# A different order inside the head pairs of a hybrid decoder layer: k groups ahead of q groups, u in a bank of its own, evictions ahead of casts, a square root in advance, sample products later, and one of the last gate weights in another place

## The chip, the cores and the metric

The kernel runs on one Trainium2 chip, on 8 of its cores at once. Each core does its own share of the rows and none waits for another. The time is the device time of one execution in microseconds (us), and the slowest core sets it.

## The reference

One step of a single-layer decoder. A pooling branch and a retention branch are merged by sigmoid gates, and a gated MLP with a short causal convolution follows. There are four prompt sequences of 2048 rows, and 128 sample sequences of 8 rows that come with states of their own. Cut to what matters (sizes: model width 2048, 8 heads with q and k of 128 and v of 256, MLP width 5632):

```python
def layer(x, pos, pool_buf, ret_state, conv_buf, ...):
    h = rmsnorm(x, g_pre_mix)
    u_pool, q, k, v, g_ret, g_a, g_r = jnp.split(h @ w_in, ...)
    pool_ext = jnp.concatenate([pool_buf, u_pool], axis=1)
    a = pool_mix(pool_ext, pos, w_pool, pool_scale)      # window means of u, 4 widths
    q = rotary(q, pos)
    k = rotary(k, pos) * (DK ** -0.5)
    o, R = retention(q, k, v, ret_state)
    o = normalise(o) * gn_gain                           # per row and head
    r = silu(g_ret) * o
    m = sigmoid(g_a) * a + sigmoid(g_r) * r
    x1 = x + rmsnorm(m @ w_out, g_post_mix)
    up = rmsnorm(x1, g_pre_ffn) @ w_up
    c = causal_dwconv(concat([conv_buf, up]), conv_w, conv_b)
    y = x1 + rmsnorm((gelu(gate(c)) * val(c)) @ w_down, g_post_ffn)
    return y, last 15 rows of pool_ext, R, last 2 rows of up

def retention(q, k, v, state0):                          # in chunks of 128 rows, head by head
    s = (q @ k.T) * dmask                                # scores with decay
    o = s @ v + (q @ R) * xi
    R = R * g_c + (k * zeta).T @ v                       # the state for the next chunk
```

## The kernel before

Each core has 1024 prompt rows (half a sequence), the 2 rows ahead of them, and 16 sample sequences of 8 rows, 128 rows in all. In the list `LOOP` they are ten row tiles: tile 0 is the sample, tile 1 holds the 2 context rows, tiles 2 to 9 are the prompt, 128 rows each. The text counts tiles in this way. The phases follow one another: a first part with the rows that come before (0 to about 143 us), four head pairs (two heads of q, k and v each, about 210 us a pair, 143 to 986 us), the out-projection (986 to 1131), the up-projection with convolution and gelu (to 1857) and the down-projection.

Every engine runs a program written out by hand. Engines wait for each other by semaphores, and each counted event has a name, such as `("tr", hp, n)`, "the transposes of tile n of pair hp are done". In the head pairs all engines walk the same list of steps, which `hp_steps()` makes, and each takes from it what is its own, in the order of the list. So the list sets at which place every engine does what, and a step moved in it is moved on all of them.

The steps, with their lines on the matmul engine (PE): `Q` is the product of one of four q and k parts (f = 0, 1 are q, 2, 3 are k) with a group c of columns, in two halves of 8 matmuls (L527); the group's result is rotated by VectorE (DVE) straight out of PSUM (L1166 to L1174). `U` is the same for the pooling branch (L553), copied out by ScalarE (ACT, L849 to L858). `va` and `vb` are the halves of a v tile (L539), copied by ACT (L840). `tr` transposes k of a tile (L574), which ACT scales (L871); `sc` is the scores (L582), masked by DVE (L1198); `o` is the heads and the new term of the state (L593, L595, L602), after which DVE updates the state (L1206), takes the statistics (L1094) and, once ACT has the square root (`sd`, L822), the reciprocal scales (L1108, L1110); ACT casts the state (L877) and normalises the heads (`nm`, L831). `ot` transposes the normalised heads (L615), and ACT evicts them (L886). `tr`, `sc` and `ot` share one PSUM bank, number 3. `g` are the gate products (L658), `a` the pooling products (L672).

The sample has 16 states per head, in steps between the others: SyncE (SP) loads a state (`arena<-sr`), ACT casts it (`cast`, L892), DVE masks k and updates the state (`seq`, L1218, L1224), PE multiplies (L643), and `qR` multiplies q with four of the cast states (L633). `so` stands for the statistics of the sample's heads. `R` (L564) makes the pair's first prompt state.

GpSimd (POOL) asks for the weights in an order of its own: `gates(hp, i)` loads one of 12 gate weights of a pair into one of six slots (L1389), and `load_wo(kc)` one of 16 pieces of the out-projection weights (L1417). Each waits until what lay there is used up:

```python
else:
    w.wait_ge(p_g, (3, (kc - 4) // 3, (kc - 4) % 3, 2))
```

In the out-projection, tile 1, the one with two rows (t = 0 in that loop), is multiplied first (L698), then eight prompt tiles and the sample (L711); after t = 2 PE transposes the two rows' result (L683), which ACT and DVE have by then normalised. For this the two rows are first put in order by four small copies (`yc`, L1575). They stand on SP behind the loads of x for the first tiles (`load_bx`, L1564) and of a gain (L1571), which wait until the last m is done. DVE's `evict_ctx` (L1264) then frees the banks of L683, which PE needs next in the second half of t = 3.

Of the kernel before, what the change touches and what calls it, by code (L numbers as in the profile page):

```python
# [99 lines left out]
def hp_steps():  # L100
# [3 lines left out]

    def sample(k):
        for _ in range(k):
            if cast[0] in (5, 9, 13) or cast[0] == 16 and ("qR", 3) not in steps:
                steps.append(("qR", (cast[0] - 1) // 4 - (cast[0] < 16)))
            if cast[0] < 16:
                steps.append(("cast", cast[0]))  # L110
                cast[0] += 1
            if seq[0] < 16 and cast[0] > min(seq[0] + 2, 15):
                steps.append(("seq", seq[0]))
                seq[0] += 1
                if seq[0] == 16:
                    steps.append(("so", 0))
                    ended.append(len(steps))
# [8 lines left out]
    steps.extend([("va", 0), ("vb", 0), ("tr", 0), ("R", 0), ("sc", 0)])  # L126
    group("Q", (0, 0), 0)
    steps.append(("sv", 0))
    group("U", (0, 0), 1)
    group("Q", (2, 0), 1)  # L130
    group("Q", (1, 0), 0)
    group("U", (1, 0), 1)
    group("Q", (3, 0), 1)
    between = {1: ("Q", (0, 1)), 2: ("Q", (2, 1)), 3: ("Q", (1, 1)), 4: ("Q", (3, 1)), 5: ("U", (0, 1)), 6: ("U", (0, 2)),
               7: ("U", (1, 1)), 8: ("U", (1, 2))}
    for n in range(1, 10):
        steps.append(("va", n))
        steps.append(("tr", n))
        if n >= 2:
            steps.append(("o", n - 1))  # L140
        if n >= 5:
            sample(1)
        steps.append(("vb", n))
        steps.append(("sc", n))
        if n >= 2:
            steps.append(("sd", n - 1))
            steps.append(("nm", n - 1))
        if n in between:
            group(*between[n], 1)
            if n >= 5:  # L150
                sample(1)
            if n >= 2:
                steps.append(("ot", n - 1))
        if n == 8:
            steps.extend([("sd", 0), ("nm", 0), ("z", (0, 0))])
        if n == 9:
            steps.append(("z", (0, 1)))
    assert seq[0] == 16 and ended[0] < steps.index(("sd", 0))
    tail = {1: [("ot", 0), ("o", 9), ("z", (0, 2))], 2: [("sd", 9), ("nm", 9), ("ot", 8), ("z", (0, 3)), ("z", (0, 4))],
            3: [("z", (1, 0))], 4: [("ot", 9), ("z", (1, 1))], 5: [("z", (1, 2))], 6: [("z", (1, 3))],  # L160
            7: [("z", (1, 4))]}
    k = 0
# [15 lines left out]
GROUP_BANK = {}  # L178
for _step, _n in HP_STEPS:
    if _step in ("Q", "U"):  # L180
        GROUP_BANK[_step, _n] = 2 * (len(GROUP_BANK) % 2) if len(GROUP_BANK) < 10 else 0
# [28 lines left out]
def build_program():  # L210
# [42 lines left out]
    with es:  # L253
# [123 lines left out]
        G = [V("G", 4096, BF16, "p (k n) -> p k n", boff=4096 * i, k=16) for i in range(6)]  # L377
        WO = V("WO", 65536, BF16, "p (k n) -> p k n", k=16)
# [56 lines left out]
        def xsrc(ti):  # L435
            if ti == SMP:
                return xs
            return xall[(7 + ti) * 128:(8 + ti) * 128, :]

# [7 lines left out]
        def tensor_program(e, w):  # L447
# [67 lines left out]
            for hp in range(4):  # L515
                for step, n in HP_STEPS:
# [60 lines left out]
                    elif step == "sc":  # L577
                        c0, c1 = cols_of(ti)
                        w.wait_ge(v_rot, (hp, 3, col_group(ti)))
# [69 lines left out]
                    elif step == "g":  # L649
# [7 lines left out]
                        for kc in range(16):  # L657
                            ins = e.matmul(ps[:, bank * 512:bank * 512 + c1 - c0], lhsT=G[i % 6][:, kc, :],  # L658
# [102 lines left out]
        def scalar_program(e, w):  # L761
# [73 lines left out]
            for hp in range(4):  # L835
                for step, n in HP_STEPS:
# [27 lines left out]
                    elif step == "tr":  # L864
# [5 lines left out]
                        for h in range(2):  # L870
                            e.activation(out=dst[:, h, :], in_=pv[:, h, :], func=AF.Copy,  # L871
                                         scale=zeta[:, is_smp(n), 2 * hp + h:2 * hp + h + 1]).then_inc(
                                a_kpp.h, a_kpp.up((hp, n)))
                    elif step == "o":
# [509 lines left out]
        def gpsimd_program(e, w):  # L1384
            def gates(hp, i):
# [3 lines left out]
                e.dma_start(out=flat(G[i % 6]), in_=wg_in[hp, i]).then_inc(d_g[i % 6].h, d_g[i % 6].up((hp, i), 16))  # L1389

            def load_qk(hp, h):
                w.wait_ge(p_q, (hp - 1, 3, 1)) if hp else w.wait_ge(p_k, (0, 6))
# [13 lines left out]
            def load_wo(kc):  # L1406
                if kc < 4:
                    w.wait_ge(p_q, (3, 3, 1))
# [6 lines left out]
                else:  # L1415
                    w.wait_ge(p_g, (3, (kc - 4) // 3, (kc - 4) % 3, 2))
# [55 lines left out]
            for kc in range(10, 16):  # L1472
# [330 lines left out]
```

## Time and profile before

| | |
|---|---|
| median of 3 runs | 2163.89 us (2160.38 to 2364.94) |
| the profiled execution | 2162.56 us |
| its span on the slowest core (core 7) | 2161.0 us |
| spans of the 8 cores | 2152.0 to 2161.0 us |
| busy on core 7: PE | 2088.3 us (97%) |
| busy on core 7: DVE, ACT, POOL | 988.2 us (46%), 784.3 us (36%), 104.7 us (5%) |
| PE busy in pairs 0 to 3 (143 to 986 us, 843 us) | 809.2 us |
| PE busy in the out-projection (986 to 1131 us, 145 us) | 140.8 us |

A span is the time from the first to the last instruction on a core; the executed time is a little longer. An engine is busy while an instruction of it runs. Busy times are averages over all of the phases; the wait that matters at a place is read from the timeline there. "L12" is line 12 of the kernel before.

### The profile page before, as it was taken

To read this page: it belongs to the slowest core of one execution; us is meant where nothing else is said; L and a number is where in the kernel's file an instruction comes from. 1 tells how busy PE (TensorE), PEld (TensorE's weight loads), DVE (VectorE), ACT (ScalarE), POOL (GpSimd) and SP (SyncE) were. 2 spreads that over 40 slices of the span, in tenths; PEclk is the share of its full clock that TensorE was granted. 3 is DMA by queue.
4 is the path that set the end of the run, shared out by engine and by line. 5 is a ranking of instruction groups with operands and counts; after the bars stand their busy time and mean duration, and the time that the engine had idled before them with its cause. 6 is when DMAs were issued, how large, how long until landed. Compare 5 with 4: busy or idle time off the path is not lost.

```text
span 2161.0 us, 32862 instructions; the slowest of 8 cores (2152.0 to 2161.0 us)
## 1 busy us (share of the span) xinstructions
PE 2088.3 (97%) x12304; PEld 1159.7 (54%) x12304; DVE 988.2 (46%) x1777; ACT 784.3 (36%) x1599; POOL 104.7 (5%) x200
## 2 busy tenths in 40 slices
PE   5999899999999999999999999999999999999998
PEld 3455566556555655564445666666666665444443
DVE  3666534662466346733555545555555543000023
ACT  2753511351145114412335555555555553000010
POOL 1000000000000000100000000000000001001000
PEclk9999999999999999999999999999999999999999
DMA  9962673166327623756756334343433336927287
GB/s 158 224 163 71 134 128 77 61 147 115 69 83 146 104 64 100 141 101 155 209 172 121 75 60 77 59 79 59 76 62 70 67 65 128 172 65 136 56 259 270
DMA packets 99552, 247.42 MB, mean 114 GB/s; under 512 B 27306, under 2 KB 61610, under 8 KB 85810
## 3 DMA queue, kind: packets, MB, share of 16 engines
q0 software_dynamic: 28736, 133.18, 36.2%
q1 hardware_dynamic: 68068, 102.70, 15.0%
q10 hardware_dynamic: 2592, 9.44, 1.1%
q8 instruction: 101, 1.65, 0.3%
q14 instruction: 55, 0.45, 0.1%
HBM read 327.83 MB, written 46.35 MB: 173 GB/s over the span
## 4 chain that ended last, share of the span: by engine, by line
PE 88%; DVE 5%; DMA 3%; issue 2%; ACT 1%; DVEq 0%; SPq 0%; POOL 0%; ACTq 0%; POOLq 0%
PE ps L732 31%; PE ps L658 16%; PE ps L748 16%; PE ps L711 6%; PE ps L527 5%; PE ps L539 4%; PE ps L506 2%; PE ps L481 2%; DMA arena<-sr 1%; DMA arena<-wk 1%; PE ps L553 1%; PE ps L672 1%; DVE arena L1094 1%; PE ps L564 1%; PE ps L469 1%
## 5 line engine op out<-in xcount | busy, mean ns | idle before, releaser
L732 PE MATMUL ps<-arena 128*128 128x384 bf16 (+1 forms) x4224 | 687.9, 326 | 1.3 <-DMA arena<-arena 1.3
L732 PEld LDWEIGHTS ps<-arena 128*128 128x128 bf16 x4224 | 413.2, 98 | 275.9 <-issue 1.7
L658 PE MATMUL ps<-arena 128*128 128x384 bf16 (+1 forms) x2304 | 379.6, 326 | 0.0
L748 PE MATMUL ps<-arena 128*128 128x512 bf16 x1584 | 342.2, 379 | 0.4 <-DVE arena L1356 0.4
L658 PEld LDWEIGHTS ps<-arena 128*128 128x128 bf16 x2304 | 224.8, 98 | 147.7
L748 PEld LDWEIGHTS ps<-arena 128*128 128x128 bf16 x1584 | 154.9, 98 | 187.4 <-issue 0.8
L1311 DVE SCALAR_TENSOR_TENSOR arena<-arena 128x1184 f32<-128x1184 f32 x88 | 127.7, 1451 | 267.2 <-ACT arena L979 256.6
L906 ACT ACTIVATE arena<-ps 128x386 f32<-128x386 f32 x144 | 70.5, 492 | 282.7 <-PE ps L658 243.5
L539 PE MATMUL ps<-arena 128*128 128x512 bf16 x640 | 152.0, 382 | 0.0
L527 PE MATMUL ps<-arena 128*128 128x384 bf16 (+2 forms) x768 | 140.8, 335 | 1.2 <-DVE arena L1174 0.9
L1314 DVE SCALAR_TENSOR_TENSOR arena<-arena 128x1184 f32<-128x1184 f32 x88 | 127.7, 1451 | 9.5 <-DVE arena L1311 0.5
L994 ACT ACTIVATE arena<-ps 128x512 bf16<-128x512 f32 x36 | 21.5, 597 | 299.0 <-PE ps L748 297.3
L711 PE MATMUL ps<-arena 128*128 128x512 bf16 x576 | 125.9, 382 | 0.0
L1356 DVE TENSOR_TENSOR arena<-ps,arena 128x512 f32<-128x512 f32 x27 | 18.7, 692 | 233.7 <-ACT arena L994 225.9
L527 PEld LDWEIGHTS ps<-arena 128*128 128x128 bf16 x768 | 73.4, 98 | 53.7 <-issue 3.9
L539 PEld LDWEIGHTS ps<-arena 128*128 128x128 bf16 x640 | 61.4, 98 | 61.1 <-issue 1.4
L711 PEld LDWEIGHTS ps<-arena 128*128 128x128 bf16 x576 | 56.5, 98 | 68.9 <-issue 2.1
L964 ACT COPY arena<-ps 128x386 f32<-128x386 f32 x88 | 42.6, 484 | 99.9 <-PE ps L732 98.1
L1330 DVE TENSOR_TENSOR arena<-arena 128x1024 bf16<-128x1024 f32 x44 | 53.9, 1226 | 43.2 <-ACT arena L943 43.2
L972 ACT COPY arena<-ps 128x256 f32<-128x256 f32 x88 | 32.9, 374 | 110.7 <-PE ps L732 110.7
L553 PE MATMUL ps<-arena 128*128 128x384 bf16 (+1 forms) x384 | 70.0, 329 | 2.5 <-DVE arena L1174 2.5
L943 ACT ACTIVATE arena<-arena 128x1184 f32<-128x1184 f32 x44 | 52.4, 1190 | 46.2 <-DVE arena L1316 43.0
(145 smaller groups left out, 1914.0 us busy)
## 6 DMA issues: line engine op xcount, KB each, us to landing
arena<-wup POOLq DMA_DIRECT2D x44, 1024.0 KB, 7.8
arena<-wg POOLq DMA_DIRECT2D x48, 512.0 KB, 8.8
arena<-wdn POOLq DMA_DIRECT2D x44, 512.0 KB, 8.0
arena<-xall SPq DMA_DIRECT2D x17, 1024.0 KB, 6.2
arena<-sr SPq DMA_DIRECT2D x64, 256.0 KB, 3.6
nr_s<-arena SPq DMA_DIRECT2D x64, 256.0 KB, 2.2
x1d<-arena SPq DMA_DIRECT2D x9, 1024.0 KB, 3.9
arena<-x1d SPq DMA_DIRECT2D x9, 1024.0 KB, 10.2
```

Of the source, the lines that this page charges most:

```text
L527: ins = e.matmul(ps[:, bank * 512:bank * 512 + c1 - c0], lhsT=QK[:, kc, f * 128:(f + 1) * 128], rhs=hT[:, kc, c0:c1], start=(kc == 0), sto ...
L539: ins = e.matmul(PSf(bank), lhsT=hT[:, kc, ti * 128:(ti + 1) * 128], rhs=Vw[:, kc, :], start=(kc == 0), stop=(kc == 15))
L553: ins = e.matmul(ps[:, bank * 512:bank * 512 + c1 - c0], lhsT=Uw[:, kc, cc * 128:(cc + 1) * 128], rhs=hT[:, kc, c0:c1], start=(kc == 0), s ...
L658: ins = e.matmul(ps[:, bank * 512:bank * 512 + c1 - c0], lhsT=G[i % 6][:, kc, :], rhs=hT[:, kc, 126 + c0:126 + c1], start=(kc == 0), stop= ...
L711: ins = e.matmul(ps[0:nr, (base + nb) * 512:(base + nb + 1) * 512], lhsT=mT[:, kc, c0:c1], rhs=WO[:, kc, nb * 512:(nb + 1) * 512], start=( ...
L732: ins = e.matmul(ps[:, bank * 512:bank * 512 + c1 - c0], lhsT=wb[:, kc, hf * 128:(hf + 1) * 128], rhs=h2T[:, kc, c0:c1], start=(kc == 0), ...
L748: ins = e.matmul(PSf(bank), lhsT=actT[:, kc, 128 * t:128 * t + 128], rhs=DS[down_slot(pc)][:, kc % 4, :], start=(kc == 0), stop=(kc == NJ ...
L906: e.activation(out=(sret, sgr, sga)[wh][:, c0:c1], in_=ps[:, bank * 512:bank * 512 + c1 - c0], func=AF.Sigmoid).then_inc(a_sg.h, a_sg.up(( ...
L943: e.activation(out=cv[(2 * j + 1) % 3], in_=cv[(2 * j + 1) % 3], func=AF.Gelu_apprx_tanh).then_inc(a_gl.h, a_gl.up(j))
L1311: e.scalar_tensor_tensor(out=cc, in0=uu[:, 1:1185], scalar=convtab[:, jidx, 1:2], in1=cc, op0=ALU.mult, op1=ALU.add).then_inc(v_cv.h, v_cv ...
L1314: e.scalar_tensor_tensor(out=cc, in0=uu[:, 0:1184], scalar=convtab[:, jidx, 0:1], in1=cc, op0=ALU.mult, op1=ALU.add).then_inc(v_cv.h, v_cv ...
L1330: e.tensor_tensor(out=actT[:, j, 0:1024], in0=gg[:, 0:1024], in1=vv[:, 0:1024], op=ALU.mult).then_inc(v_cv.h, v_cv.up())
```

## The change

1. In the list of steps, k groups (f = 2, 3) come ahead of q groups (f = 0, 1), in the head of a pair and between the tiles, where the k groups of the second column group now follow tiles 1 and 2 and the q groups tiles 3 and 4. The scores wait for q's rotation too.
2. The first two `U` groups of a pair write PSUM bank 5 (`FIRST_BANKS`); before, they took banks 0 and 2 in turn with the q and k groups.
3. A new step `root` on ACT, behind the scores of tile 0, takes a square root of a constant.
4. Between the tiles from 5 on, the update of a sample state (`seq`) comes first, then `ot`, then the next `cast`; before, the cast came ahead of `ot`. In the head of a pair an update follows its cast one cast later than before.
5. The last `qR` of a pair moves from tile 7 to behind the heads of tile 8, and the last window sum `z` comes one gate earlier.
6. The last gate weights, (3, 11), go into the space of k (`GX`), which is free by then. So the piece kc = 15 of the out-projection weights can take slot 5 of the gates earlier; it is asked for first, and then 10 to 14. Two waits of weight loads name q's second part now, as the groups have changed places.

```diff
+    def sweep():
+        if cast[0] in (5, 9, 13):
+            steps.append(("qR", (cast[0] - 1) // 4 - 1))
+        if seq[0] == 15:
+            steps.append(("qR", 3))
+
+    def mask_cast():
+        if cast[0] < 16:
+            steps.append(("cast", cast[0]))
+            cast[0] += 1
+
+    def update(lag):
+        if seq[0] < 16 and cast[0] >= min(seq[0] + lag, 16):
+            steps.append(("seq", seq[0]))
+            seq[0] += 1
...
     def sample(k):
         for _ in range(k):
-            if cast[0] in (5, 9, 13) or cast[0] == 16 and ("qR", 3) not in steps:
-                steps.append(("qR", (cast[0] - 1) // 4 - (cast[0] < 16)))
...
+            if seq[0] < 16:
+                sweep()
+            mask_cast()
+            update(3)
...
-    steps.extend([("va", 0), ("vb", 0), ("tr", 0), ("R", 0), ("sc", 0)])
+    steps.extend([("va", 0), ("vb", 0), ("tr", 0), ("R", 0), ("sc", 0), ("root", 0)])
     group("Q", (0, 0), 0)
     steps.append(("sv", 0))
+    group("Q", (2, 0), 1)
     group("U", (0, 0), 1)
-    group("Q", (2, 0), 1)
+    group("Q", (3, 0), 1)
     group("Q", (1, 0), 0)
     group("U", (1, 0), 1)
-    group("Q", (3, 0), 1)
-    between = {1: ("Q", (0, 1)), 2: ("Q", (2, 1)), 3: ("Q", (1, 1)), 4: ("Q", (3, 1)), 5: ("U", (0, 1)), 6: ("U", (0, 2)),
+    between = {1: ("Q", (2, 1)), 2: ("Q", (3, 1)), 3: ("Q", (0, 1)), 4: ("Q", (1, 1)), 5: ("U", (0, 1)), 6: ("U", (0, 2)),
...
             if n >= 5:
-                sample(1)
+                if seq[0] < 16:
+                    sweep()
+                update(2)
             if n >= 2:
                 steps.append(("ot", n - 1))
+            if n >= 5:
+                mask_cast()
...
+FIRST_BANKS = (0, 2, 0, 2, 0, 2, 5, 0, 2, 5)
...
-        GROUP_BANK[_step, _n] = 2 * (len(GROUP_BANK) % 2) if len(GROUP_BANK) < 10 else 0
+        GROUP_BANK[_step, _n] = FIRST_BANKS[len(GROUP_BANK)] if len(GROUP_BANK) < 10 else 0
...
+        GX = V("kT", 4096, BF16, "p (k n) -> p k n", k=16)
...
                     elif step == "sc":
                         c0, c1 = cols_of(ti)
+                        w.wait_ge(v_rot, (hp, 1, col_group(ti)))
                         w.wait_ge(v_rot, (hp, 3, col_group(ti)))
...
+                    elif step == "root":
+                        w.wait_own(a_gn)
+                        e.activation(out=stat[:, 36:37], in_=epsd[:, 0, 0:1], func=AF.Sqrt, scale=1.0, bias=0.0).then_inc(
+                            a_gn.h, a_gn.up())
...
             def load_wo(kc):
                 if kc < 4:
-                    w.wait_ge(p_q, (3, 3, 1))
+                    w.wait_ge(p_q, (3, 1, 1))
...
-                    w.wait_ge(p_g, (3, (kc - 4) // 3, (kc - 4) % 3, 2))
+                    i = kc - 4 if kc < 15 else 5
+                    w.wait_ge(p_g, (3, i // 3, i % 3, 2))
...
-            for kc in range(10, 16):
+            for kc in (15, 10, 11, 12, 13, 14):
                 load_wo(kc)
```

In the order of instructions, four places show it. The first is PE in the head of pair 0, from the first group after the scores of tile 0 (x16 is a whole group, x8 a half; 386 and 512 columns are q and k, 401 columns are u; the 256 columns are products of the sample). Before:

```order
L527 MATMUL ps<-arena 128x386 x16
L624 MATMUL ps<-arena 128x256 x2
L553 MATMUL ps<-arena 128x401 x16
L527 MATMUL ps<-arena 128x512 x16
L527 MATMUL ps<-arena 128x386 x16
L553 MATMUL ps<-arena 128x401 x8
L643 MATMUL ps<-arena 128x256 x2
L553 MATMUL ps<-arena 128x401 x8
L527 MATMUL ps<-arena 128x512 x8
L643 MATMUL ps<-arena 128x256 x2
L527 MATMUL ps<-arena 128x512 x8
```

The same place after the change, where q and k are L548, u is L574 and the sample L646 and L665:

```order
L548 MATMUL ps<-arena 128x386 x16
L646 MATMUL ps<-arena 128x256 x2
L548 MATMUL ps<-arena 128x512 x16
L574 MATMUL ps<-arena 128x401 x16
L548 MATMUL ps<-arena 128x512 x8
L665 MATMUL ps<-arena 128x256 x2
L548 MATMUL ps<-arena 128x512 x8
L548 MATMUL ps<-arena 128x386 x16
L574 MATMUL ps<-arena 128x401 x8
L665 MATMUL ps<-arena 128x256 x2
L574 MATMUL ps<-arena 128x401 x8
```

The last group ahead of tile 1 was k's second part and is now u; k's second part has moved two groups forward.

The second place is ACT between tiles 5 and 6, with the semaphores that are waited for (`d_st` is the load of a state, `p_u` a u group, `p_att` a product of the attention). Before:

```order
L892 CAST arena<-arena 128x512 [waits d_st4]
L849 CAST arena<-ps 128x384 [waits p_u]
L892 CAST arena<-arena 128x512 [waits d_st0]
L886 COPY arena<-ps 128x4x128 [waits p_att]
L871 ACTIVATE arena<-ps,arena 128x128 [waits p_att]
```

After, with the cast on L918, the copy of u on L871, the eviction on L912 and the scaled k on L893:

```order
L918 CAST arena<-arena 128x512 [waits d_st4]
L871 CAST arena<-ps 128x384 [waits p_u]
L912 COPY arena<-ps 128x4x128 [waits p_att]
L918 CAST arena<-arena 128x512 [waits d_st0]
L893 ACTIVATE arena<-ps,arena 128x128 [waits p_att]
```

The second cast, which waits for a state, stood ahead of the eviction and now stands behind it.

The third place is GpSimd at the end of pair 3, where it asks for the last weights (`wg` gates, `wo` out-projection, `wup` up-projection). Before:

```order
L1417 DMA arena<-wo 128x2048 [waits v_z,p_att,d_np]
L1417 DMA arena<-wo 128x2048
L1389 DMA arena<-wg 128x2048 [waits p_g] x2
L1417 DMA arena<-wo 128x2048 [waits p_g] x6
L1478 DMA arena<-wup 128x4096 [waits v_m]
```

After:

```order
L1446 DMA arena<-wo 128x2048 [waits v_z,p_att,d_np]
L1446 DMA arena<-wo 128x2048
L1417 DMA arena<-wg 128x2048 [waits p_g] x2
L1446 DMA arena<-wo 128x2048
L1446 DMA arena<-wo 128x2048 [waits p_g] x5
L1507 DMA arena<-wup 128x4096 [waits v_m]
```

Of the six last pieces, one needs no wait of its own any more, and the last of them waits for a gate that is one earlier.

The fourth place is PE in tile 7 and the start of tile 8, where the 32-row products are the last `qR` (L633 before, L655 after). Before:

```order
L633 MATMUL ps<-arena 32x256 x8
L643 MATMUL ps<-arena 128x256 x2
L615 MATMUL ps<-arena 128x128 x4
L539 MATMUL ps<-arena 128x512 x8
L574 MATMUL ps<-arena 128x128 x2
L593 MATMUL ps<-arena 128x256
L595 MATMUL ps<-arena 128x256
L593 MATMUL ps<-arena 128x256
L595 MATMUL ps<-arena 128x256
L602 MATMUL ps<-arena 128x256 x2
```

After:

```order
L665 MATMUL ps<-arena 128x256 x2
L637 MATMUL ps<-arena 128x128 x4
L560 MATMUL ps<-arena 128x512 x8
L595 MATMUL ps<-arena 128x128 x2
L615 MATMUL ps<-arena 128x256
L617 MATMUL ps<-arena 128x256
L615 MATMUL ps<-arena 128x256
L617 MATMUL ps<-arena 128x256
L624 MATMUL ps<-arena 128x256 x2
L655 MATMUL ps<-arena 32x256 x8
```

The product has moved behind half a v tile, a transpose, the heads and the new term of the state.

## Rows read from the trace of the kernel before

**Rows 1.** Spans and mean granted clock of two cores.

```profile
core 2: 2159.3 us, clock 0.997
...
core 7: 2161.0 us, clock 0.995
```

**Rows 2.** Waits of PE, core 7, 140 to 1040 us: total, times, longest.

```profile
PE ps L574 <- DVE arena L1174: 9.6, 8, 1.5
PE ps L615 <- ACT arena L831: 8.8, 6, 2.1
PE ps L574 <- ACT arena L886: 7.5, 8, 1.8
...
PE ps L553 <- DVE arena L1174: 2.5, 4, 0.6
```

**Rows 3.** Timeline, head of pair 1, core 7: start, duration, [idle before <-releaser].

```profile
384.61 1.53 PE L553 MATMUL ps<-arena 128*128 128x401 bf16 x8 [0.64 <-DVE arena L1174]
...
394.64 0.27 PE L574 MATMUL ps<-arena 128*128 128x128 bf16 x2 [1.52 <-DVE arena L1174]
```

**Rows 4.** Timeline of pair 1, tiles 1 and 2, core 7.

```profile
404.62 1.28 ACT L822 ACT_TABLE_LOAD   x1
...
407.98 0.23 PE L615 MATMUL ps<-arena 2*128 2x2 bf16 x4 [0.69 <-DVE arena L1224]
```

**Rows 5.** Timeline of pair 1, tiles 5 to 7, three engines of core 7.

```profile
433.26 0.62 ACT L892 CAST arena<-arena 128x512 bf16<-128x512 f32 x1 [0.67 <-DMA arena<-sr]
...
434.51 0.27 PE L574 MATMUL ps<-arena 128*128 128x128 bf16 x2 [0.32 <-ACT arena L886]
...
436.53 0.62 ACT L877 CAST arena<-arena 128x512 bf16<-128x512 f32 x1 [1.03 <-DVE arena L1206]
...
438.06 0.20 ACT L822 ACTIVATE arena<-arena 128x2 f32<-128x2 f32 x1
...
438.88 0.15 DVE L1108 RECIPROCAL arena<-arena 128x2 f32<-128x2 f32 x1
```

**Rows 6.** Timeline of pair 1, tiles 7 and 8, core 7.

```profile
448.85 1.02 ACT L831 ACTIVATE arena<-ps,arena 128x256 bf16<-128x256 f32 x2 [1.14 <-DVE arena L1110]
...
450.52 0.40 PE L633 MATMUL ps<-arena 128*32 128x256 bf16 x8 [0.74 <-ACT arena L892]
...
460.38 0.38 PE L615 MATMUL ps<-arena 128*128 128x128 bf16 x4 [1.76 <-ACT arena L831]
```

**Rows 7.** Timeline of the out-projection's start, core 7 (SPq: SP's queue).

```profile
986.36 0.53 POOL L1417 DMA_DIRECT2D arena<-wo  x1 [7.28 <-PE ps L672]
...
990.44 1.22 SPq L1564 DMA_DIRECT2D arena<-xall  x1
...
994.29 0.60 PE L698 MATMUL ps<-arena 128*2 128x512 bf16 x4 [4.16 <-DMA arena<-wo]
...
1007.36 1.91 ACT L927 ACTIVATE arena<-arena 2x2048 bf16<-2x2048 f32 x1 [11.62 <-DMA arena<-arena]
...
1024.24 10.96 PE L711 MATMUL ps<-arena 128*128 128x512 bf16 x50
...
1029.68 0.18 DVE L1264 COPY arena<-ps 128x32 bf16<-128x32 bf16 x1
```

**Rows 8.** DMA issues, core 7, 340 to 480 us: count, KB each, us to landing.

```profile
arena<-sr SPq DMA_DIRECT2D x16, 256.0 KB, 3.5
...
arena<-masks SPq DMA_DIRECT2D x1, 256.0 KB, 14.3
```

**Rows 9.** DMA issues, core 7, 985 to 1012 us.

```profile
arena<-xall SPq DMA_DIRECT2D x1, 1024.0 KB, 16.0
```

**Rows 10.** Waits of PE, core 2, 140 to 1040 us.

```profile
PE ps L574 <- ACT arena L886: 5.0, 8, 1.9
...
PE ps L698 <- DMA arena<-wo: 2.5, 1, 2.5
PE ps L683 <- DVE arena L1285: 1.0, 1, 1.0
```

More of the change, by code:

```diff
@@ L103, in hp_steps @@
     cast, seq, ended = [0], [0], []
+    def sweep():
[11 more added lines that the diff above has]
+            seq[0] += 1
+            if seq[0] == 16:
+                steps.append(("so", 0))
+                ended.append(len(steps))
     def sample(k):
         for _ in range(k):
-            if cast[0] in (5, 9, 13) or cast[0] == 16 and ("qR", 3) not in steps:
-                steps.append(("qR", (cast[0] - 1) // 4 - (cast[0] < 16)))
[L109 to L117, printed above, removed]
+            if seq[0] < 16:
+                sweep()
+            mask_cast()
+            update(3)
     def group(kind, n, inside):
@@ L159, in hp_steps @@
     tail = {1: [("ot", 0), ("o", 9), ("z", (0, 2))], 2: [("sd", 9), ("nm", 9), ("ot", 8), ("z", (0, 3)), ("z", (0, 4))],
-            3: [("z", (1, 0))], 4: [("ot", 9), ("z", (1, 1))], 5: [("z", (1, 2))], 6: [("z", (1, 3))],
-            7: [("z", (1, 4))]}
+            3: [("z", (1, 0))], 4: [("ot", 9), ("z", (1, 1))], 5: [("z", (1, 2))],
+            6: [("z", (1, 3)), ("z", (1, 4))]}
     k = 0
@@ L438, in xsrc, with gate_slot @@
             return xall[(7 + ti) * 128:(8 + ti) * 128, :]
+        def gate_slot(hp, i):
+            return GX if (hp, i) == (3, 11) else G[i % 6]
         def is_smp(n):
@@ L657, in tensor_program @@
                         for kc in range(16):
-                            ins = e.matmul(ps[:, bank * 512:bank * 512 + c1 - c0], lhsT=G[i % 6][:, kc, :],
+                            ins = e.matmul(ps[:, bank * 512:bank * 512 + c1 - c0], lhsT=gate_slot(hp, i)[:, kc, :],
                                            rhs=hT[:, kc, 126 + c0:126 + c1], start=(kc == 0), stop=(kc == 15))
@@ L1388, in gates @@
                               (hp - 1, (i + 6) // 3, (i + 6) % 3, 2))
-                e.dma_start(out=flat(G[i % 6]), in_=wg_in[hp, i]).then_inc(d_g[i % 6].h, d_g[i % 6].up((hp, i), 16))
+                if (hp, i) == (3, 11):
+                    w.wait_ge(p_att, ("kv", 3, 9))
+                e.dma_start(out=flat(gate_slot(hp, i)), in_=wg_in[hp, i]).then_inc(d_g[i % 6].h, d_g[i % 6].up((hp, i), 16))
             def load_qk(hp, h):
-                w.wait_ge(p_q, (hp - 1, 3, 1)) if hp else w.wait_ge(p_k, (0, 6))
+                w.wait_ge(p_q, (hp - 1, 1, 1)) if hp else w.wait_ge(p_k, (0, 6))
                 e.dma_start(out=flat(QK)[:, h * 4096:(h + 1) * 4096], in_=wqk_in[hp, h]).then_inc(
```

## The prediction

> **What bounds the kernel now.** I read the cores first, then the waits of the matmul engine (PE), then the timeline around each of those waits. The time is that of the slowest core, and PE has work nearly all the time, so only PE's own gaps can be given back. [rows 1] show core 7 at 2161.0 us and core 2 close behind at 2159.3. [rows 2] list the larger sums of what PE waits for on core 7 in the part that is changed; the smaller ones stand in the timelines. The head pairs hold 9.6 + 2.5 us behind rotations on VectorE (DVE), 8.8 behind the normalised heads and 0.7 more at the first of them [rows 4], 7.5 behind evictions of transposed heads on ScalarE (ACT) and four times 0.74, 3.0, behind casts of sample states [rows 6]; the out-projection holds 4.2 behind its last weight piece [rows 7]. That is 36.3 us, 1.7% of the span, and no edit reaches other gaps. A change of 2% (43 us) is about what a measurement of this kernel can tell from none, so even a complete success stays below it.
>
> **k ahead of q, and u in a bank of its own.** The two waits of [rows 3] are of one kind: a matmul stands right behind a group whose rotation DVE has not finished. The u group waits 0.64 us for a bank that a k group's rotation still reads, and the transpose of tile 1 waits 1.52 us beyond half a v tile for k's rotation. The 9.6 us are eight such waits: in each of four pairs 1.52 us at tile 1 and, by what is left, about 0.87 at tile 5. In the new order a q group and a u group stand between k's last group and tile 1, and at tile 5 two q groups; u writes bank 5, which nobody reads until head outputs of tile 1. New is that the scores wait for q's rotation. Behind that wait would stand all of PE, but the scores have a whole v tile ahead of them where the transpose had half: another 8 matmuls of 512 columns, 1.7 us at the pace of the 50 in 10.96 us of [rows 7], plus heads and sample products. That covers 1.52 and 0.87. DVE's work is the same, k's rotation is only done earlier. The u groups' copies on ACT come some 3.5 us later in the head; GpSimd waits for the last u group alone, which stays. Between 0 and 12.1 us; I take all 12.1.
>
> **The early root.** In pairs 1 to 3 the first square root of the pair makes ACT load a table, 1.28 us, in the middle of the chain that ends at the transposed heads of tile 1, and PE waits 0.69 us there, which the trace puts down to the sums that DVE starts only then [rows 4]. With the table loaded while the pair's first groups run, the chain ends 1.28 us sooner, which is 0.59 to spare. Its new place delays one cast, whose result is used two groups later. Three times 0.69 is 2.1 us, and pair 0, which has no wait there, gains nothing.
>
> **Eviction ahead of the cast.** ACT takes its instructions in order. In the first two of [rows 5] the cast waits 0.67 us for a load of a sample state, the eviction of the transposed heads stands behind it, and the next transpose, which needs that PSUM bank, waits 0.32 us on PE. The 7.5 us are eight waits of this kind. With the eviction first, all go, if the cast does not then hold what follows it. Behind it stand the scaled k, the cast of R, the next cast, the v copy and the square root, and then the heads that PE waits for one tile later; the other three of [rows 5] show the room in that chain: ACT idles 1.03 us before the cast of R, which waits for DVE anyway, and the square root is done at 438.26 where DVE comes for it at 438.88, 0.6 us more. So PE sees a cast only when it blocks ACT for over about 1.6 us, and the longest of the eight waits is 1.8 us [rows 2] with 0.5 us of it the cast itself. I take 7.5, between 0 and 7.5.
>
> **Sample products later.** PE waits 0.74 us for the last sample cast in tile 7 [rows 6], 3.0 us in four pairs. The product moves behind the heads of tile 8 and no longer waits. What is late next is the transposed heads of tile 7: the normalisation runs 1.02 us from 448.85 and PE comes to them about 0.1 us before it can go on, 0.5 us in four pairs. The statistics of the sample do not in fact move on DVE: before and after they stand between the last state update and the mask of tile 8, ahead of the scales for which PE waits 1.76 us at 460.38. Only the product's own 0.4 us of PE work, which now falls into that wait, makes it shorter. Of 8.8 + 0.7 - 2.1 = 7.4 us there go four times 0.4, about 1.5. For this part 3.0 - 0.5 + 1.5 = 4.0, between 3.0 and 10.4 if the statistics did get out of the way.
>
> **The last weights.** The last piece of the out-projection weights is asked for at 986.36, after the last gate, and PE waits 4.16 us for it [rows 7]. Now the last one to be asked for is a gate earlier, the 7.28 us that GpSimd idles ahead of that row; with the same 7.9 us from issue to use it is there before PE comes to it. So the 4.16 go. But the next thing to be late is the row tile with two rows: its result is put in order by four small copies, which land at 1007.36 whatever PE does, because SyncE has put 1 MB of x ahead of them at 990.44, and that lands 16.0 us after its issue [rows 9]. This x is asked for when the last product m is ready, and that time is not moved against the rest by the new loads. From the landing DVE needs until 1029.86 to free the bank that PE uses at 1024.24 + 32 of its matmuls = 1031.2. PE can come only 1.3 us earlier before it waits there, plus what the copies land earlier because the weight piece no longer shares the DMA engines. Core 2 waits there already, 1.0 us, and 2.5 for the weights [rows 10]. The piece was asked for 4 us ahead of x and had part of the way to itself, so I take about 1 us on core 7 and half of it on core 2, whose piece comes sooner: 2.3 us on core 7 and 0.5 on core 2, between 0 and 4.2. The Trainium skill (Trainium Kernel Development and Optimization, Key Constraints) says that DMAs issued from SP, ACT and POOL all run on the same 16 engines and interleave. By that alone piece and x share the engines evenly from 990.44 to 994.29, x would land 1.9 us sooner, an estimate, and core 2 would gain 1.9 us instead of 0.5. The rows do not settle which.
>
> **The sum.** Core 7: 12.1 + 2.1 + 7.5 + 4.0 + 2.3 = 28.0 us, so 2133.0. Core 2 has the same except 5.0 us behind evictions [rows 10] and 0.5 at the end: 12.1 + 2.1 + 5.0 + 4.0 + 0.5 = 23.7, so 2135.6, and it becomes the slowest core. The profiled execution took 2162.56 us, 1.6 more than its span, and lies 1.3 below the median of 2163.89. So 2135.6 + 1.6 = 2137.2: **2137 us**, a gain of 1.2%.
>
> **Rivals.** (1) The end of the out-projection is freed in full, or the statistics do get out of the way of tile 8's scales. Then up to 3 us at the end and up to 6 in the pairs come on top: 2130. For it speaks that the weight piece and x share the engines; against it that DVE's order is unchanged around the statistics. (2) The waits on ACT only move: the casts, now behind the evictions, hold the next tile's heads, and 7.5 + 3.0 us come back as waits for normalised heads. Then 28.0 - 10.5 = 17.5 on core 7, 2143.5 + 1.6 = 2145. For it speaks that ACT takes instructions in order and these casts wait for a DMA in [rows 5]; against it the 1.6 us of room. (3) Slower than before: the state loads land late enough that the casts block ACT for long. They are asked for when a state has been updated, and land 3.5 us later, but another 256 KB load of SyncE in the same stretch took 14.3 [rows 8]. Each us beyond the room of 1.6 is paid at two casts of each of four pairs, eight times. From 3.5 + 1.6 + 25/8, about 8.2 us, the gain is used up; at 14.3 it is 8 x 9.2 = 74 us lost against 25 gained, 2162.56 + 49, about 2211. Against it: nothing in the change issues these loads in another order, and no eviction behind such a cast makes PE wait over 1.8 us now [rows 2]. (4) The change does not do what it says because something takes the place of k's rotation: a score waits for q's. It would need the wait to be over the 1.7 us of the second half of v; each us is paid four times, and 12.1 us would fall to some 6: 2143, close to (2) and counted with it.
>
> **How the numbers follow.** Forecast 0.60, (1) 0.18, (2) with (4) 0.18, (3) 0.04. The range takes in (1) with its full return, 36.3 us on core 7 and some 33 on core 2, so 2128, and (2) with the 1.3 us by which the median lies above the profiled execution and a little noise, 2148. Faster by over 2% would need 2120.6, more than all the gaps on the list: 0.02. Slower by over 2% needs (3) at its worst: 0.03. The rest is 0.95.
>
> **What would show it.** In the profile after: no wait of PE for a rotation at tiles 1 and 5 or at u; no table load between the v copy and the first square root of a pair; casts that wait for the state load behind the evictions and no wait of the transposes at tiles 6 and 7; a small wait at tile 7's transposed heads and about 1.4 us at tile 8's; no wait for weights, but one at the transposes of the two-row tile or in the third row tile behind it. The prediction is wrong if waits for normalised heads add up to over 8 us, if scores wait, or if the out-projection waits nowhere.

## The result and the profile after

The changed kernel takes 2133.86 us (median of 4 runs, lowest 2132.99) against 2162.41 before in the same comparison. The ratio is 0.9869, with a 95% interval of 0.9856 to 0.9882. The forecast was 2137. All ratios here leave out runs in which the cores of a die ran disturbed, some tens to hundreds of us longer; a median can hold such runs, so the ratio counts where the two differ.

The spans of three cores (before: [rows 1]):

```profile
core 2: 2124.2 us, clock 0.996
core 3: 2131.5 us, clock 0.995
...
core 7: 2129.4 us, clock 0.996
```

Core 7 has 31.6 us less and core 2 has 35.1 less. The slowest core is now core 3, followed by core 4 with 2131.1, and not core 2. The waits of PE on core 7, 140 to 1040 us (total, times, longest; before: [rows 2]):

```profile
PE ps L637 <- ACT arena L853: 6.2, 5, 1.7
PE ps L705 <- DVE arena L1311: 4.6, 1, 4.6
PE ps L548 <- DVE arena L1200: 0.9, 1, 0.9
PE ps L637 <- issue: 0.3, 1, 0.3
PE ps L637 <- DVE arena L1250: 0.2, 1, 0.2
```

The waits for rotations at the transposes and at u, the waits behind evictions, at the sample products and for weights are gone. What is left of the heads (L637) is 6.7 us in all. New is one wait of 4.6 us at L705, the transposes of the two-row tile in the out-projection.

The head of pair 1 (timeline of core 7; before: [rows 3, 4]). L574 is now u, L560 v, L595 the transposes of k, L637 those of the heads, L844 the square root and L898 the new one in advance:

```profile
378.56 1.53 PE L574 MATMUL ps<-arena 128*128 128x401 bf16 x8
...
381.51 1.89 PE L560 MATMUL ps<-arena 128*128 128x512 bf16 x8
383.24 0.27 PE L595 MATMUL ps<-arena 128*128 128x128 bf16 x2
...
395.83 0.25 PE L637 MATMUL ps<-arena 2*128 2x2 bf16 x4
...
364.97 1.28 ACT L898 ACT_TABLE_LOAD   x1
...
392.62 0.59 ACT L862 CAST arena<-ps 128x512 bf16<-128x512 f32 x1
393.14 0.20 ACT L844 ACTIVATE arena<-arena 2x2 f32<-2x2 f32 x1
```

Nothing waits, and the table load stands 28 us ahead of the square root. Tiles 7 and 8 of the same pair (ACT, DVE and PE; before: [rows 5, 6]):

```profile
427.78 0.62 ACT L912 COPY arena<-ps 128x512 bf16<-128x512 bf16 x1
430.06 0.62 ACT L918 CAST arena<-arena 128x512 bf16<-128x512 f32 x1 [1.66 <-DMA arena<-sr]
...
432.43 0.62 ACT L918 CAST arena<-arena 128x512 bf16<-128x512 f32 x1 [0.71 <-DMA arena<-sr]
...
433.74 0.17 DVE L1134 RECIPROCAL arena<-arena 128x2 f32<-128x2 f32 x1 [0.30 <-ACT arena L844]
...
435.53 0.38 PE L637 MATMUL ps<-arena 128*128 128x128 bf16 x4 [0.52 <-ACT arena L853]
...
444.82 0.38 PE L637 MATMUL ps<-arena 128*128 128x128 bf16 x4 [1.32 <-ACT arena L853]
```

The eviction runs ahead of the cast, and the casts still wait for states, 1.66 and 0.71 us. Here they use up the room of 1.6 us: DVE waits for the square root, and PE waits 0.52 us at the end of tile 7. In the other three pairs of this core it waits 0.28, 0.16 and 0.12 us there, and on core 2 0.12 us in all four. A gap of 0.12 us is too short for the list of waits; the rows show it between the end of one product, 840.26 + 0.38, and the start of the next (pair 3):

```profile
840.26 0.38 PE L665 MATMUL ps<-arena 128*128 128x256 bf16 x2
840.76 0.38 PE L637 MATMUL ps<-arena 128*128 128x128 bf16 x4
```

At the end of tile 8, where PE transposes the heads of tile 7, 1.32 us are left in each pair but one, where it is 1.7.

The start of the out-projection (SP, ACT, DVE and PE; before: [rows 7]). L1593 is the load of x, L1604 the four small copies, L1308 DVE's reading of a tile's banks:

```profile
957.88 0.42 SPq L1593 DMA_DIRECT2D arena<-xall  x1
...
958.71 2.81 SPq L1604 DMA_DIRECT2D arena<-arena  x4
...
975.37 1.91 ACT L953 ACTIVATE arena<-arena 2x2048 bf16<-2x2048 f32 x1 [16.74 <-DMA arena<-arena]
...
987.72 2.29 DVE L1308 TENSOR_TENSOR arena<-ps,arena 128x2048 f32<-128x2048 f32 x1
...
990.16 0.56 PE L705 MATMUL ps<-arena 2*128 2x2 bf16 x16 [4.65 <-DVE arena L1311]
```

PE is ready for the two-row tile 4.65 us before it can go on. The bank it needs holds tile t = 1, and DVE reads that at 987.72, behind its whole chain for the two rows, which began when the copies had landed. So from the landing at 975.37 to the free bank at 990.01 it is 14.64 us whatever PE does. The copies were issued behind x, and x takes no less time than the 16.0 us before ([rows 9]), here among the DMA issues of 953 to 980 us:

```profile
arena<-xall SPq DMA_DIRECT2D x1, 1024.0 KB, 17.3
```

The clock pays too. Three stretches of core 7 after (us, busy of each engine, PEclk, DMA share, GB/s):

```profile
960.00:984.00 24.00, 24.00 (x113) 10.88 (x111) 4.69 (x3) 4.93 (x5) 0.53 (x1) 1.00 0.74 178
987.70:994.50 6.80, 4.34 (x26) 1.88 (x27) 4.71 (x3) 1.75 (x1) 0.00 (x0) 0.50 0.67 240
995.00:1005.00 10.00, 10.00 (x48) 4.53 (x47) 7.32 (x6) 4.22 (x6) 0.00 (x0) 1.00 0.76 118
```

From 987.7 to 994.5 the granted clock is 0.50, the lower of the two levels (1.2 instead of 2.4 GHz); PE idles from 985.5 to 990.2. It works 4.34 us of the stretch, and half of these, about 2 us, is lost on top of the wait. Before, the wait for weights was followed by 3.4 us at 0.50.

Summed by phase, from the first and last PE rows of each in the timelines (us; mean over the 8 cores, then cores 0, 2 and 7):

```
                          mean    core 0   core 2   core 7
head pairs, before       841.4     839.2    843.4    843.9
head pairs, after        812.7     813.3    812.3    812.8
out-projection, before   133.1     131.9    134.4    134.3
out-projection, after    133.7     134.1    130.4    135.2
```

The whole gain comes from the pairs, 28.7 us in the mean. The out-projection gained nothing.

### The profile page after: what moved, and what is told of

The parts are those of the page before. It is cut to its first block, busy times and chain, and to the rows that moved or that the text cites. A ratio compares the mean times of both kernels' runs of the same rounds, so it can differ in the third digit from the quotient of the medians.

```text
span 2131.5 us, 32860 instructions; the slowest of 8 cores (2124.2 to 2131.5 us)
## 1 busy us (share of the span) xinstructions
PE 2084.3 (98%) x12304; PEld 1160.6 (54%) x12304; DVE 988.8 (46%) x1777; ACT 784.4 (37%) x1603; POOL 104.6 (5%) x200
## 4 chain that ended last, share of the span: by engine, by line
PE 94%; DMA 2%; DVE 2%; issue 1%; ACT 1%; DVEq 0%; POOL 0%; SPq 0%; ACTq 0%; POOLq 0%
PE ps L754 32%; PE ps L680 18%; PE ps L770 16%; PE ps L548 6%; PE ps L560 6%; PE ps L733 5%; PE ps L574 2%; PE ps L527 2%; PE ps L502 2%; DMA arena<-wk 1%; DMA arena<-arena 1%; PE ps L694 1%; PE ps L585 1%; PE ps L665 1%; PE ps L490 1%
## 5 line engine op out<-in xcount | busy, mean ns | idle before, releaser
L560 PE MATMUL ps<-arena 128*128 128x512 bf16 x640 | 150.4, 379 | 0.0
L548 PE MATMUL ps<-arena 128*128 128x384 bf16 (+2 forms) x768 | 140.8, 335 | 1.2 <-DVE arena L1200 0.9
L548 PEld LDWEIGHTS ps<-arena 128*128 128x128 bf16 x768 | 73.4, 98 | 53.2 <-issue 3.9
L560 PEld LDWEIGHTS ps<-arena 128*128 128x128 bf16 x640 | 61.1, 98 | 60.0
L574 PE MATMUL ps<-arena 128*128 128x384 bf16 (+1 forms) x384 | 70.0, 329 | 0.0
```

Source lines behind the costliest of these rows:

```text
L560: ins = e.matmul(PSf(bank), lhsT=hT[:, kc, ti * 128:(ti + 1) * 128], rhs=Vw[:, kc, :], start=(kc == 0), stop=(kc == 15))
```

## The experiments

The theory after the result: (a) the pairs gained by the waits that the list named, and each was worth some 0.16 us more than its idle time; (b) part 6 only moved its wait, because the small copies set the end. Means by phase as above, then the results:

```
kernel                   pairs  out-proj.  ratio to before (95%)
before                   841.4    133.1
changed                  812.7    133.7   0.9869 (0.9856 to 0.9882)
k_first                  828.5    133.3   0.9934 (0.9914 to 0.9953)
k_first_old_banks        834.9    133.5   0.9967 (0.9953 to 0.9982)
evict_first              834.4    133.7   0.9964 (0.9951 to 0.9977)
root_only                839.7    133.8   0.9989 (0.9976 to 1.0002)
weights_only             841.6    133.2   1.0000 (0.9988 to 1.0012)
weights_back             812.9    133.7   0.9865 (0.9844 to 0.9887)
yc_first                 813.0    129.9   0.9843 (0.9824 to 0.9862)
so_late                  808.1    133.2   0.9842 (0.9820 to 0.9865)
both                     808.2    129.7   0.9820 (0.9801 to 0.9839)
yc_ahead                 808.2    128.6   0.9818 (0.9803 to 0.9834)
yc_ahead_old_weights     808.8    131.8   0.9838 (0.9816 to 0.9859)
```

**Parts 1 and 2 alone**, on the kernel before (the groups between the tiles and the wait of the scores for q change with them, as in the change):

```diff
...
+    group("Q", (2, 0), 1)
     group("U", (0, 0), 1)
-    group("Q", (2, 0), 1)
+    group("Q", (3, 0), 1)
...
+FIRST_BANKS = (0, 2, 0, 2, 0, 2, 5, 0, 2, 5)
```

> The kernel before with only parts 1 and 2 of the change (k groups ahead of q groups, u in bank 5). Theory: the 12 waits for rotations go, and each costs PE more than the idle time that the profile lists, by about 0.16 us, since the idle time is counted from the end of a matmul whose next one would have started earlier: 12.1 + 12 x 0.16 = 14.0 us less from the first q group to the end of the pairs, time about 2148. Rival, the list of waits is the whole price: 12.1 us less, 2150. Rival, the scores wait for q instead: 6 us less or under, and waits on the scores' line.

Measured: 2148.74 us, pairs 12.9 us shorter in the mean. No score waits and no rotation is waited for. That lies between the 12.1 of the list and the 14.0 of the theory, and the run doesn't tell them apart: the evictions that it leaves as they were wait longer on core 0 (7.2 us against 4.2), and the pairs hold one stretch more at the lower clock. In the mean of the cores the idle time of the listed waits falls by 11.3 us, 1.6 less than the pairs.

**The same without the bank.**

```diff
-FIRST_BANKS = (0, 2, 0, 2, 0, 2, 5, 0, 2, 5)
+        GROUP_BANK[_step, _n] = 2 * (len(GROUP_BANK) % 2) if len(GROUP_BANK) < 10 else 0
```

> As the last one, but u takes banks 0 and 2 in turn as before. Theory: the new order alone takes u away from the bank that a rotation reads, so the bank of its own is worth nothing: the same time within 1 us. Rival: u's wait of 0.64 us in each pair stays, 4 x (0.64 + 0.16) = 3.2 us more than with bank 5.

The theory fell, and more than the rival says is lost: 6.4 us of the pairs, half of the part's gain. With two banks in turn PE comes back to a bank while DVE still rotates out of it, twice in each pair (core 7, pair 1; L527 is k's second part, L553 u):

```profile
379.05 1.89 PE L527 MATMUL ps<-arena 128*128 128x512 bf16 x8 [0.52 <-DVE arena L1175]
...
386.13 1.53 PE L553 MATMUL ps<-arena 128*128 128x401 bf16 x8 [0.63 <-DVE arena L1175]
```

The third bank is not u's comfort alone; it gives the rotations of k a group more of time.

**Evictions ahead of casts alone.**

```diff
             if n >= 5:
-                sample(1)
...
+                if seq[0] < 16 and cast[0] + (cast[0] < 16) > min(seq[0] + 2, 15):
+                    steps.append(("seq", seq[0]))
...
             if n >= 2:
                 steps.append(("ot", n - 1))
+            if n >= 5 and cast[0] < 16:
+                steps.append(("cast", cast[0]))
+                cast[0] += 1
```

> The kernel before with only the evictions of the transposed heads ahead of the casts between tiles 5 and 8. Theory: the eight waits of the transposes behind evictions go, on core 7 7.5 + 8 x 0.16 = 8.8 us, on core 0 4.2 + 1.3 = 5.5 us; the slowest core gains about 8, so 2154. Rival, the casts now hold the next tile's heads: waits for normalised heads grow by as much, and the time moves by 3 us or less.

Measured: 2155.04 us, pairs 7.0 us shorter in the mean. Before, these waits were 5.7 us in the mean of the 8 cores, from 4.0 to 8.7; with 8 x 0.16 more that is 7.0 (the lower clock is worth 0.4 us of the difference). Of cores 0, 2 and 7 none has a wait of the transposes behind an eviction left, and on core 2 alone waits for heads have grown, by 1.8 us. Rival (2) of the prediction, that the waits on ACT only move, is out as a rule and true in single places.

**The root alone.**

```diff
-    steps.extend([("va", 0), ("vb", 0), ("tr", 0), ("R", 0), ("sc", 0)])
+    steps.extend([("va", 0), ("vb", 0), ("tr", 0), ("R", 0), ("sc", 0), ("root", 0)])
```

> The kernel before with only part 3 of the change (a square root in advance). Theory: the wait of 0.69 us at the transposed heads of tile 1 goes in pairs 1 to 3, 3 x (0.69 + 0.16) = 2.6 us of the pairs on every core. Rival: the chain of tile 1 is bound by the sums on DVE, which the profile names, and nothing changes; or the early table load delays a cast and gives the wait back elsewhere, 0 to 1 us.

Measured: pairs 1.7 us shorter in the mean, and the time is not told apart from before (the interval reaches 1.0002). The listed waits for heads fall from 8.8 + 0.7 to 7.4 on cores 0 and 7, which are the 2.1 us. With the overlap that would be 2.6. What is missing is the clock: all eight cores have a stretch of 3.4 us at 0.50 in the pairs here (near 877 us), and the kernel before had four such stretches, which makes 0.85 us in the mean.

**Part 6 alone**, on the kernel before, and **all but part 6**, on the changed one (the space of the last gate weights goes with the line shown):

```diff
-            for kc in range(10, 16):
+            for kc in (15, 10, 11, 12, 13, 14):
```

> The kernel before with only part 6 of the change (last gate weights in k's space, piece 15 asked for first). Theory: the wait for weights goes on all cores and comes back at the transposes of the two-row tile, whose bank DVE frees about 14.7 us after the small copies land, and these land when x has landed: from the last gate product to the last product of the out-projection the mean over the cores moves by 1 us or less, and the time by 2 or less, 2160 to 2164. Rival, the part is worth its wait: 2.5 to 4 us less, 2158 to 2160.

> The changed kernel without part 6: the last gate weights in slot 5 again and piece 15 of the out-projection weights asked for last. Theory: the end of the out-projection's start is set by the small copies either way, so the wait for weights of 2 to 4 us comes back and the wait at the two-row transposes shrinks by as much: the out-projection's mean over the cores stays at 133 to 134 us and the time within 2 us of the changed kernel, 2132 to 2136. Rival, part 6 has given its 2 to 4 us and the pairs' change lost them: 2136 to 2138.

Both came out by the theory. The ratio of part 6 alone is 1.0000, and the changed kernel without it has the same mean out-projection, 133.7 us (2131.82 and 2133.38 us in the runs that its ratio counts). The wait changes its place, as core 7 shows with part 6 alone and then with all but part 6 (L687 and L702 are the two-row transposes, L717 the first product):

```profile
PE ps L687 <- DVE arena L1289: 4.8, 1, 4.8
```

```profile
PE ps L717 <- DMA arena<-wo: 2.5, 1, 2.5
...
PE ps L702 <- DVE arena L1308: 0.6, 1, 0.6
```

**Small copies ahead of x**, on the changed kernel:

```diff
-            load_bx(1)
             w.wait_ge(a_b, "yc")
...
+            load_bx(1)
```

> The changed kernel with SyncE's four small copies issued ahead of the load of x for the first prompt tile instead of behind it; nothing else differs. Theory: the copies land late because that 1 MB stands ahead of them, so they now land some 10 us after the last m or sooner, DVE's 14.7 us chain ends before PE comes (28.4 us after the last m), the wait of 1.4 to 4.6 us at the two-row transposes goes and with it the stretches at granted clock 0.5 there; the out-projection takes about 129 us on every core instead of 130.4 to 136.1, and the time is about 2127. Rival, the copies are late because all transfers of that stretch share the DMA engines: landing 15 to 18 us after m as now, no gain. Rival, x for the first prompt tile is then late: a new wait of 3 to 4 us in the next row tiles, 2133.

2130.45 us, half of the gain in time that was expected; the mean out-projection gains 3.8 us of 4.7. Times after the last m are counted here from SP's first issue behind it (957.07 on core 7 of the changed kernel). On cores 0, 2, 4 and 6 ACT starts on the copied rows 10.6 to 11.7 us after it and no wait is left (128.6 us); on the odd cores it starts after 15.0 to 15.8, and 1.4 to 2.1 us of waiting stay. Ahead of the copies now stands the load of the gain, and whether that holds them the last runs tell. Before this edit ACT started after 15.0 to 18.3 us. That x is asked for 3.5 us later harms nothing.

**Sample statistics later**, on the changed kernel:

```diff
-            if seq[0] == 16:
-                steps.append(("so", 0))
...
+        if n == 8:
+            steps.append(("so", 0))
         if n in between:
```

> The changed kernel with the statistics of the sample's heads moved behind the scales and the normalisation of tile 7 in the list of steps, where the change left them ahead of tile 8's mask. Theory: these 1.9 us on DVE are what the transposed heads of tile 7 wait for, 1.32 us in each of four pairs; all four go, 4 x (1.32 + 0.16) = 5.9 us, pairs 806.8 us in the mean and the time 2128. Rival, something else on ACT or DVE is as late (the last state update, the u copies): under 3 us. Rival, the sample's own heads come late at the first gate: the same waits at another line.

2130.02 us, pairs 4.6 us shorter in the mean and on core 5. The statistics were the cause; on that core no wait at the transposes of heads (L637) is left in the list:

```profile
PE ps L705 <- DVE arena L1311: 1.2, 1, 1.2
PE ps L548 <- DVE arena L1200: 0.9, 1, 0.9
PE ps L615 <- ACT arena L853: 0.5, 2, 0.3
```

The theory's sum should have been 6.3 us, as the wait of the last pair was 1.67 and not 1.32. Of the 1.7 us that are missing, 0.5 are at L615 and new (the heads' products behind a normalisation). Much of the rest is overlap that does not come back: at the old place the heads now start just as the bar before them ends (441.33 and 441.34 us on core 5).

> The changed kernel with the two edits of the runs before this one, small copies ahead of x and sample statistics behind tile 7's scales. Theory: they add, pairs about 807 us and out-projection about 129 us on every core: 2121 to 2122. Rival: with PE earlier at the end of the pairs the weights of the gates or of the out-projection come late and 2 us or more are lost again: 2124 or more.

With both edits 2124.37 us. The pairs add up (808.2); in the out-projection four cores still start on the copied rows about 15 us after m and wait 1.1 to 1.8 us, so the rival's number came out, though not for its reason: the gates and weights are in time.

**Copies ahead of both large loads**, with the statistics later, and **the same without part 6**:

```diff
+            w.wait_ge(a_b, "yc")
+            for nb in range(4):
+                e.dma_start(out=yc[0:2, nb * 512:(nb + 1) * 512], in_=yg[32 * nb:32 * nb + 2, 0:512]).then_inc(
...
             e.dma_start(out=GB, in_=gvec[0].partition_broadcast(128)).then_inc(d_gb.h, d_gb.up("mix", 16))
             load_bx(1)
-            w.wait_ge(a_b, "yc")
```

> The changed kernel with the small copies ahead of both large loads, of the gain as well as of x, and the sample statistics behind tile 7's scales. Theory: on the cores where the copies landed 15 us after the last m they stood behind the gain; now they land 4 to 8 us after it on all cores, no core waits at the two-row transposes, the out-projection is 128.6 us on every core, and the time about 2120. Rival: the gain is then late where DVE multiplies with it, and the wait at the two-row transposes stays at over 1 us: 2123 or more.

> The last kernel without part 6 of the change. Theory: with the copies out of the way the wait for the last weight piece is on the path, so part 6 is now worth its wait of 1.7 to 4.2 us, with 0.16 us for each wait and a stretch at granted clock 0.5 on some cores: the out-projection is 2 to 6 us longer, time 2123 to 2126. Rival: nothing changes, since the weights come in time once x and the gain are asked for later: 2120.

The first is the fastest kernel of this study: 2122.19 us, ratio 0.9818 against the change's 0.9869, and the intervals don't meet. Against the run with both edits the ratio does not tell it apart (0.9820), but the traces do. All cores start on the copies' rows 9.1 to 12.2 us after m, none waits at the two-row transposes, none falls to the lower clock there, and the out-projection is 128.6 us on seven cores and 129.0 on core 6, which waits 0.24 us for `evict_ctx`. Its start on core 7 (L1602 are the copies, L1604 the gain, L1593 x):

```profile
953.88 2.56 SPq L1602 DMA_DIRECT2D arena<-arena  x4
956.48 0.47 SPq L1604 DMA_DIRECT2D arena<-gvec  x1
956.99 0.41 SPq L1593 DMA_DIRECT2D arena<-xall  x1
...
962.78 1.91 ACT L953 ACTIVATE arena<-arena 2x2048 bf16<-2x2048 f32 x1 [8.97 <-DMA arena<-arena]
...
980.61 0.55 PE L705 MATMUL ps<-arena 2*128 2x2 bf16 x16
```

Without part 6 this kernel takes 3.2 us more in the out-projection and 2126.81 us in all. The ratios' intervals overlap, but the runs that they count do not (2126.17 to 2127.03 us against 2121.64 to 2123.63). So part 6 is worth its wait, but only once the copies are out of the way; in the change it is worth nothing.

## Why the prediction was right, and where it was wrong

The time (2133.86) lies in the range, 3 us under the forecast, and a gain of 1.3% is clear of an interval of 0.13% to either side; the 2% that the prediction takes for the limit of a measurement is too large. That the number came so near is in part luck. Two steps missed in opposite directions: on core 7 the pairs gained 31.1 us where 25.7 were foretold, and the out-projection lost 0.9 where 2.3 were to be gained. Core 2, by whose span the forecast was made, gained 35.1 us and not 23.7. Rival (1), 2130, is almost as near, but neither of its conditions came about in the change: the statistics got out of the way only in so_late, and the end was freed on all cores only with the copies ahead of both loads.

- **k ahead, own bank, 12.1 us:** shown. No rotation is waited for and the scores don't wait. That the new order without the bank would leave half of it was not in the working.
- **Early root, 2.1 us:** shown; 0.69 us in three pairs, and nothing in pair 0.
- **Eviction ahead of the cast, 7.5 us on core 7:** shown. The room of 1.6 us behind the casts was estimated well enough: it is used up clearly once in four pairs on core 7. The longest wait of this kind on any core is 1.06 us (core 1, pair 0), where two casts had waited 2.01 and 1.58 us for states.
- **Sample products later, 4.0 us:** shown to a tenth where it can be read. The heads at the end of tile 8 wait 1.32 us, for 1.76 - 0.4 = 1.36 foretold, and the statistics that did not move on DVE are the cause (so_late). The small wait foretold for every pair at the end of tile 7, about 0.1 us, is the 0.12 us there. No run has this part alone. The parts that ran alone gain 12.9, 7.0 and 1.7 of the 28.7 us; the 7.1 that are left, or about 5.6 without the stretches at the lower clock (an estimate, with 1.7 us for each), are more than the 4.0.
- **No edit reaches other gaps:** this does not hold. Before, a pooling product of pair 3 waits half a us for the last window sum (core 7):

```profile
PE ps L672 <- DVE arena L1143: 0.5, 1, 0.5
```

Part 5 moves that sum one gate earlier. The wait is still there with parts 1 and 2, 3 or 4 alone, and gone after the change.

- **The sum:** the term that was mis-sized is the price of a wait, which the prediction put at its idle time. Core 0 has no stretch at the lower clock in the pairs, before or after. Its listed waits there, without one at the first product that stays, fall from 29.3 us in 32 waits to 6.9 in 7, but its pairs get 25.9 us shorter, not 22.4. The 3.5 us over are about 0.14 us for each of 25 waits. The rows show why: a group of eight matmuls is drawn 1.89 us long, yet the next one starts 1.73 us after it when nothing is waited for (381.51 and 383.24, above). Idle time is counted from the end of the drawn bar, so a wait costs that overlap too, 0.16 us behind this bar. On core 7 the idle time falls by 25.9 us, 25 waits at 0.14 make 3.5, and a stretch of 3.4 us at granted 0.50 (at 881 us before) has gone, 1.7: together 31.1, which is what its pairs got shorter.
- **The last weights, +2.3 us on core 7 and +0.5 on core 2:** this step failed. Measured: 0.9 us lost on core 7, 4.0 gained on core 2, 0.5 lost in the mean. The limit itself was about where the prediction had it. Before, PE comes to its banks 1.3 us after `evict_ctx` has freed them, and 1.8 us after DVE has read the bank of t = 1. That read stands behind the two-row chain, and the wait now shows there (core 7, bank read and two-row transposes before):

```profile
1019.71 2.29 DVE L1282 TENSOR_TENSOR arena<-ps,arena 128x2048 f32<-128x2048 f32 x1
...
1023.76 0.55 PE L683 MATMUL ps<-arena 2*128 2x2 bf16 x16
```

Two terms had the wrong size. The copies were to come 1 us sooner; on core 7 ACT starts on them 18.3 us after the last m, 17.7 before, so the transposes come only 1.0 us earlier. And the price of the clock was not in the working: what follows the transposes takes 1.9 us longer there, because the stretch at the lower clock now lies behind the wait. On core 2 the copies come 4.0 us sooner (15.0 us, 19.0 before), and so does the end. Whether part 6 brings x sooner one profile of each kernel cannot tell: x lands 16.5 us after m before and 16.7 after the change in the mean, and 0.3 and 0.9 us sooner with part 6 in the two pairs of kernels that differ by it alone, but from 14.4 to 18.1 on the cores of one run. The place was named among the signs, the price was not.

- **The rule that was weighed** (the Trainium skill, Trainium Kernel Development and Optimization, Key Constraints: DMAs from the queues of SP, ACT and POOL run on the same 16 engines and interleave) would have given an x 1.9 us sooner, by the estimate. The rows don't show that gain. It fits the rule that the copies, even ahead of both loads, need some 6 us from the last issue while other loads are on the way (956.44 to 962.78 on core 7); no run shows what they take alone.
- **The order in one queue:** it moves the copies by 6 us. ACT starts on them 17.0 us after m in the mean behind gain and x, 13.2 behind the gain, 11.0 ahead of both.
- **The slowest core:** core 2 was forecast, since it waited at the two-row transposes already; in the profiled execution it is core 3, where the copies came among the latest this time (18.3 us after m, core 2: 15.0).

## What to carry to other kernels

When a wait is to be taken from the bound engine, follow the next thing it will ask for there to the DMA issue that starts its chain, and look at what stands ahead of that issue in its queue; a short transfer behind a megabyte is the next wait. Count a wait of the matmul engine as its idle time plus the overlap of the bar before it, and look whether the clock fell behind it. And when a group is moved nearer to others that one engine empties, count the banks in turn: the order gained half, the third bank the other half.

## What the runs showed of the hardware

- The granted clock of TensorE fell at the wait in the out-projection: to 0.50 for 6.8 us with 4.6 us of idle time on cores 3, 4 and 7, for 3.4 us with 2.5 to 3.7 on cores 0, 5 and 6, and not at all with 2.7 on core 1 and 1.4 on core 2. Beyond the wait and its overlap the out-projection was 1.5 to 2.7 us longer than 128.6 us on the six cores, and 0.3 to 0.4 on the two. In the fastest kernel, with no wait there, it does not fall.
- The landing of a 1 MB load asked for at the same point of the program differs by 3.7 us between the cores of one run (14.4 to 18.1 us after the last m).
